# Two pairs of column tiles per block of the contraction in a one-core hybrid decoder step, with a ring of six accumulators

## The chip, the cores and the metric

One of the eight cores of a Trainium2 chip runs the whole program. The metric is the device time of one execution in microseconds; a lower number is better. The kernel before takes 1270.36 us (median of three runs, 1267.73 to 1273.26).

## What is computed

One inference step of a two-layer decoder for 256 prompt tokens and 32 sample tokens (8 sequences of 4), 288 columns in all, with a width of 1024 (8 tiles of 128). Every sub-layer is sandwiched between two norms, and the weight products carry most of the work:

```python
def rmsnorm(x, w):
    y = xf * lax.rsqrt(jnp.mean(xf * xf, axis=-1, keepdims=True) + NORM_EPS)
    return (y * w)
def ffn_sublayer(x, pre_w, w_gate, w_up, w_down, post_w):
    h = rmsnorm(x, pre_w)
    y = (jax.nn.silu(h @ w_gate) * (h @ w_up)) @ w_down
    return x + rmsnorm(y, post_w)
```

Layer 0 mixes with a short convolution and block-sparse attention over a paged cache (h @ w_in, then y @ w_out), layer 1 with a state-space mixer (again w_in and w_out, with a convolution, a small dt product and a scan). Each mixer is followed by `ffn_sublayer`.

## The kernel before

**Layout.** Activations stand transposed: 8 tiles of 128 features by 288 columns (`X`, `Y`). A projection goes over pairs of output tiles, 256 weight columns each, called a unit. A unit is loaded into a ring of five buffers and then split into a higher part (ACT, `split` at L1215, a rounding copy, L1222) and a lower part (DVE, `split` at L1564, the difference, L1569), each in two halves of four blocks. The split weights stand in `WHL`, which has two buffers per stage, `i % 2` for unit i. The operand is split likewise: `hx[:, k, 0, :]` by ACT (`scaled`, L1213) and `hx[:, k, 1, :]` by DVE (`rest`, L1560 or L1558). A product of one 128-block is three matmuls on TensorE (PE), lines L715 to L717.

**Order on PE.** `project` (L697) takes a pair of tiles at a time into two accumulators. The first pair goes block by block (for each k both tiles), since the operand is still being made: `ready(k)` waits for block k. Later pairs go tile by tile. `after(pair)` puts the sums of squares of a norm (`sum_square`, L685, one fp32 matmul with ones) behind a pair: `ffn_square` (L769) all eight behind the first pair of gate-up and of the input projection, `squares` (L734) two at a time behind the pairs of an output projection. There are eight banks: four accumulators `acc` in a ring (`acc_open`, L669, waits until the tile four before is evicted), two for transposes (`trb`), two for scores and sums (`scb`).

**What is waited for.** A unit's split waits for `done[i-2]`, the full accumulators of the unit that had the buffer before. On ACT and DVE the splits stand at fixed places of the program, as `next_split(i)`, which splits unit i+2. ACT's `post_norm` (L1377) squares the evicted tiles, takes the root (L1210) and then splits the next unit; `pre_norm` (L1391) scales eight blocks, squares eight, and takes the next root. DVE's `post_norm` (L1909) evicts eight tiles (L1919, or L1917 in layer 1), takes the reciprocal (L1548), and then for each k scales Y (L1928), adds it to X (L1932) and writes the lower operand part of three blocks earlier; at k = 3 it splits a unit. DVE's `ffn` (L1938) starts with a reciprocal, evicts the two gate tiles (L1946), splits, evicts the two up tiles (L1949), and so on.

**The stages**, in time: input projection and attention (to about 328 us), output projection of layer 0, gate-up (22 pairs), down projection, input projection of layer 1 (two pairs, the dt product at L1006, then 18 pairs with the convolutions on DVE), the scan, output projection of layer 1, gate-up, down projection, the last transposes. Ahead of the first output projection two small transposes go through both `trb` banks and are copied out to `coT_a`, by ACT (L1375) and by DVE (L1907).

## Time and profile before

| | |
|---|---|
| Median of three runs | 1270.36 us (1267.73 to 1273.26) |
| The profiled execution | 1266.44 us |
| Its span in the profile | 1264.7 us, granted TensorE clock 0.918 on average |
| PE busy | 1133.6 us (90%), 8699 matmuls |
| Weight loads of PE busy | 1007.6 us (80%) |
| DVE busy | 759.8 us (60%) |
| ACT busy | 464.0 us (37%) |
| GpSimd busy | 46.1 us (4%) |
| HBM | 162 GB/s over the span |

All times in the text are microseconds from the start of the span of this one execution. Matmuls overlap: a row shows one with 0.29 us, while the next starts 0.13 us later, so rates are read from starts and counts. A number in square brackets at the end of a timeline's row is how long the engine sat idle before the row, with what ended the wait. The granted clock is a share of 2.4 GHz; the clock has two levels, 1.2 and 2.4 GHz, and a number between 0.5 and 1 is a mixture over the stretch.

### The profile page before, as it was taken

To read this page: it belongs to the slowest core of one execution; us is meant where nothing else is said; L and a number is where in the kernel's file an instruction comes from. 1 tells how busy PE (TensorE), PEld (TensorE's weight loads), DVE (VectorE), ACT (ScalarE), POOL (GpSimd) and SP (SyncE) were. 2 spreads that over 40 slices of the span, in tenths; PEclk is the share of its full clock that TensorE was granted. 3 is DMA by queue.
4 is the path that set the end of the run, shared out by engine and by line. 5 is a ranking of instruction groups with operands and counts; after the bars stand their busy time and mean duration, and the time that the engine had idled before them with its cause. 6 is when DMAs were issued, how large, how long until landed. Compare 5 with 4: busy or idle time off the path is not lost.

```text
span 1264.7 us, 21721 instructions
## 1 busy us (share of the span) xinstructions
PE 1133.6 (90%) x8699; PEld 1007.6 (80%) x8699; DVE 759.8 (60%) x1544; ACT 464.0 (37%) x742; POOL 46.1 (4%) x90
## 2 busy tenths in 40 slices
PE   5999999688779999998997997879978979999997
PEld 4898788333579999997797995656657969999995
DVE  3454677453465666535789884787756356666444
ACT  3332334211344444433463433431115344444431
POOL 3003100000000000000000010110000000000000
PEclk9899999787789999999898996887867989999998
DMA  9361999999643554454244540880003425554411
GB/s 288 101 200 51 347 350 344 347 348 292 201 127 109 166 166 159 158 177 134 67 136 131 167 134 1 256 295 9 17 1 100 156 78 166 167 166 159 151 59 38
DMA packets 194103, 206.18 MB, mean 163 GB/s; under 512 B 8232, under 2 KB 186621, under 8 KB 193951
## 3 DMA queue, kind: packets, MB, share of 16 engines
q1 hardware_dynamic: 172626, 177.49, 44.5%
q10 hardware_dynamic: 17904, 16.30, 4.1%
q0 software_dynamic: 3472, 10.99, 2.8%
q8 instruction: 69, 1.13, 0.4%
q14 instruction: 32, 0.26, 0.1%
HBM read 192.59 MB, written 12.17 MB: 162 GB/s over the span
## 4 chain that ended last, share of the span: by engine, by line
PE 78%; DVE 12%; DMA 4%; ACT 2%; issue 1%; ACTq 1%; SPq 1%; POOL 1%; DVEq 0%; POOLq 0%
PE acc L715 18%; PE acc L717 18%; PE acc L716 18%; PE scb L691 3%; PE scb L936 2%; DVE WHL L1569 2%; PE acc L1153 2%; PE trb L804 2%; DVE Z L2174 2%; PE acc L804 1%; DMA Z<-in_cache_k_dram 1%; PE scb L825 1%; SPq L497 1%; DMA ring<-in_state_ssm_dram 1%; DVE Y L1928 1%
## 5 line engine op out<-in xcount | busy, mean ns | idle before, releaser
L1222 ACT ACTIVATE WHL<-ring 128x1024 fp32r<-128x1024 f32 x224 | 221.2, 1036 | 360.5 <-PE acc L717 360.5
L1569 DVE TENSOR_TENSOR WHL<-ring,WHL 128x1024 fp32r<-128x1024 f32 x224 | 259.9, 1202 | 115.9 <-ACT WHL L1222 115.9
L715 PE MATMUL acc<-HX,WHL 128*128 128x288 f32 x928 | 282.9, 305 | 32.6 <-DVE HX L1560 19.0
L716 PE MATMUL acc<-HX,WHL 128*128 128x288 f32 x928 | 279.1, 301 | 0.0
L717 PE MATMUL acc<-HX,WHL 128*128 128x288 f32 x928 | 278.4, 300 | 0.0
L715 PEld LDWEIGHTS acc<-HX,WHL 128*128 128x128 f32 x928 | 180.0, 194 | 35.9 <-issue 31.6
L716 PEld LDWEIGHTS acc<-HX,WHL 128*128 128x128 f32 x928 | 181.6, 196 | 0.3
L717 PEld LDWEIGHTS acc<-HX,WHL 128*128 128x128 f32 x928 | 181.0, 195 | 0.0
L715 PE MATMUL acc<-G,WHL 128*128 128x288 f32 x480 | 145.3, 303 | 12.3 <-DVE G L1560 7.7
L716 PE MATMUL acc<-G,WHL 128*128 128x288 f32 x480 | 143.4, 299 | 0.0
L717 PE MATMUL acc<-G,WHL 128*128 128x288 f32 x480 | 143.1, 298 | 0.0
L715 PE MATMUL acc<-HID,WHL 128*128 128x288 f32 x352 | 104.8, 298 | 0.0
L716 PE MATMUL acc<-HID,WHL 128*128 128x288 f32 x352 | 103.6, 294 | 0.0
L717 PE MATMUL acc<-HID,WHL 128*128 128x288 f32 x352 | 103.4, 294 | 0.0
L715 PEld LDWEIGHTS acc<-G,WHL 128*128 128x128 f32 x480 | 92.1, 192 | 13.9 <-issue 8.9
L716 PEld LDWEIGHTS acc<-G,WHL 128*128 128x128 f32 x480 | 92.9, 194 | 0.2
L717 PEld LDWEIGHTS acc<-G,WHL 128*128 128x128 f32 x480 | 92.8, 193 | 0.0
L716 PEld LDWEIGHTS acc<-HID,WHL 128*128 128x128 f32 x352 | 66.5, 189 | 0.2
L717 PEld LDWEIGHTS acc<-HID,WHL 128*128 128x128 f32 x352 | 66.4, 189 | 0.0
L715 PEld LDWEIGHTS acc<-HID,WHL 128*128 128x128 f32 x352 | 66.0, 187 | 0.2
L1949 DVE TENSOR_TENSOR Z<-acc,RR 128x288 f32<-128x288 f32 x44 | 20.0, 454 | 50.1 <-PE acc L717 50.1
L2132 DVE SCALAR_TENSOR_TENSOR ring<-ring,dec,acc 128x128 f32<-128x128 f32 x128 | 34.6, 343 | 20.0 <-PE acc L1066 18.9
(344 smaller groups left out, 1548.5 us busy)
## 6 DMA issues: line engine op xcount, KB each, us to landing
ring<-in_l_w_in_dram SPq DMA_DIRECT2D x32, 1024.0 KB, 5.3
Z<-in_cache_k_dram SPq DMA_DIRECT2D x100, 256.0 KB, 6.4
ring<-in_l_ffn_gate_dram SPq DMA_DIRECT2D x22, 1024.0 KB, 5.2
ring<-in_l_ffn_up_dram SPq DMA_DIRECT2D x22, 1024.0 KB, 5.3
ring<-in_l_ffn_down_dram SPq DMA_DIRECT2D x16, 1024.0 KB, 5.2
Z<-in_cache_v_dram SPq DMA_DIRECT2D x60, 256.0 KB, 6.8
ring<-in_l_w_out_dram SPq DMA_DIRECT2D x12, 1024.0 KB, 7.7
ring<-in_cache_v_dram SPq DMA_DIRECT2D x36, 256.0 KB, 7.7
```

The source lines that it names most:

```text
L691: pe.matmul(stat[:, 0:NT], ones[:, :], SQ[:, n_sq[0] % 4, :], start=(count == 0), stop=(count == total - 1)).then_inc(sq_used, 1)
L715: pe.matmul(out, w[:, 0, at:at + P], rhs[:, k, 0, :], start=(k == 0), stop=False)
L716: pe.matmul(out, w[:, 0, at:at + P], rhs[:, k, 1, :], start=False, stop=False)
L717: last = pe.matmul(out, w[:, 1, at:at + P], rhs[:, k, 0, :], start=False, stop=(k == kdim - 1))
L804: last = pe.transpose(TURNED[q][jp][:, hh * P:(hh + 1) * P], kv[:, s, 4 * q + hh, 2 * jp:2 * jp + 2, :].rearrange("p j d -> p (j d)"), ide ...
L936: last = pe.matmul(bank[j * QT:(j + 1) * QT, :], S[:, b, s, j * QT:(j + 1) * QT], (kv2 if IN_KV2[b] else kv)[:, s, :, j, :], start=(s == 0 ...
L1153: pe.matmul(bank[rows, t * P:(t + 1) * P], XDT[:, gp, t, cols], SEG[:, hh, t * P:(t + 1) * P], start=True, stop=True)
L1222: act.activation(WHL[part_of[i]][:, i % 2, 0, half], ring[:, u % R, half], ACT.Copy).then_inc(w_hi, 1)
L1569: dve.tensor_tensor(w[:, i % 2, 1, half], ring[:, unit_of[i] % R, half], w[:, i % 2, 0, half], ALU.subtract).then_inc(w_lo, 1)
L1949: free(dve.tensor_tensor(us[:, r, :], take()[:, 0:NT], RR[:, :], ALU.mult))
L2132: last = dve.scalar_tensor_tensor(st[:, k, :], st[:, k, :], dec[:, k, b:b + 1], bank[:, hh * NST:(hh + 1) * NST], ALU.mult, ALU.add)
L2174: last = dve.tensor_scalar(SEG[0:rows, hh, cols], bank[0:rows, cols], tc[0:rows, t, AC + h:AC + h + 1], 0.0, ALU.subtract, ALU.min)
```

## The change

**Blocks of four tiles.** `project` gets an argument `together`. With it the first two pairs go together: for each block k all four tiles, 12 matmuls, and then `between(k)`. It is used for the output projection of layer 0 (nothing between), gate-up of both layers and the first two pairs of the input projection of layer 1 (there `input_squares` puts the sum for block k-1 behind block k). Both units must be split before the block gets far, since tiles 2 and 3 belong to the second.

**A ring of six.** In the projection stages the two `trb` banks join the accumulators; `BANK_OF` and `LAST_IN` give each tile its bank and the tile that had it before. In front of the uses of `trb` on either side PE gets waits.

**ACT and DVE.** `pre_norm` squares each block right after scaling it. `next_split` at the end of `post_norm` stands before the root (ACT) and before the reciprocal (DVE).

```diff
+        ring4, ring6 = acc, acc + trb
+        BANK_OF, LAST_IN = [], []
+        for first, last, banks in ((0, ACC_OUT0, ring4), (ACC_OUT0, ACC_SSD, ring6), (ACC_SSD, ACC_OUT1, ring4), (ACC_OUT1, ACC_END, ring6)):
+            for n in range(first, last):
+                bank = banks[(n - first) % len(banks)]
+                LAST_IN.append(max((m for m in range(n) if BANK_OF[m] is bank), default=None))
+                BANK_OF.append(bank)
...
             def acc_open():
                 n = n_acc[0]
                 n_acc[0] += 1
-                if n >= 4:
-                    pe.wait_ge(acc_free, n - 3)
-                return acc[n % 4]
+                if LAST_IN[n] is not None:
+                    pe.wait_ge(acc_free, LAST_IN[n] + 1)
+                return BANK_OF[n]
...
+            def project_together(i, rhs, ready, between):
+
+                banks = [acc_open() for _ in range(4)]
+                for k in range(KD):
+                    ready(k)
+                    for t in range(4):
+                        u, tile = i + t // 2, t % 2
+                        if tile == 0 and k % 4 == 0:
+                            pe.wait_ge(*lo[u][k // 4])
+                        last = tile_pass(u, banks[t][:, 0:NT], tile, k, k * UC + tile * P, rhs, k == 0, k == KD - 1)
+                        if k == KD - 1:
+                            last.then_inc(acc_full, 1)
+                    if between:
+                        between(k)
...
-                for pair in range(tiles // 2):
+                if together:
+                    project_together(i, rhs, ready, together)
+                    i += 2
+                for pair in range(2 if together else 0, tiles // 2):
...
+            def input_squares(k):
+
+                if k:
+                    sum_square((k - 1, KD))
+                if k == KD - 1:
+                    sum_square((k, KD))
...
-            out_project(N_OUT0, KD, HX1, hx_ready(KD))
+            for sem_tr in (tr_act, tr_dve):
+                pe.wait_ge(sem_tr, (TR_COA + 2) // 2)
+            out_project(N_OUT0, KD, HX1, hx_ready(KD), together=lambda k: None)
 
             def ffn(i, hx, base, hid, hid_base):
-                project(i, 2 * FM, KD, hx, hx_ready(base), after=ffn_square)
+                project(i, 2 * FM, KD, hx, hx_ready(base), together=input_squares)
...
-            project(N_IN1, 2 * DT_POS, KD, HX1, hx_ready(3 * KD), after=ffn_square)
+            project(N_IN1, 2 * DT_POS, KD, HX1, hx_ready(3 * KD), together=input_squares)
...
                 if n < 2:
-                    pe.wait_ge(tr_act if n == 0 else tr_dve, TR_CO // 2)
+                    pe.wait_ge(acc_free, ACC_SSD)
...
+            for sem_tr in (tr_act, tr_dve):
+                pe.wait_ge(sem_tr, TR_Y // 2)
             out_project(N_OUT1, CX, G1, hx_ready(4 * KD))
             ffn(N_GU1, G1, 4 * KD + CX, HID[1], FM)
...
+            pe.wait_ge(acc_free, ACC_END)
...
                     for r in range(2):
                         act.wait_ge(acc_free, first_acc + k + r + 1)
                         square(Y[:, k + r, :])
+                next_split(i)
                 root(D)
-                next_split(i)
...
                     scaled(hx, k, col + k)
-                for k in range(KD):
                     square(X[:, k, :])
                 root(D)
...
+                next_split(i)
                 reciprocal_root()
...
-                    if k == 3:
-                        next_split(i)
```

Three places show the new order. The first is DVE at the end of the output projection of layer 0 (Y is the evicted tile, RR the reciprocal, HX the operand of gate-up, WHL the split weights). Before:

```order
L1919 COPY Y<-acc 128x288 [waits acc_full] x2
L1548 RECIPROCAL RR<-RT 128x288 [waits rt_made]
L1928 SCALAR_TENSOR_TENSOR Y<-Y,par,RR 128x288 [waits acc_free,r_made]
L1928 SCALAR_TENSOR_TENSOR Y<-Y,par,RR 128x288
L1932 TENSOR_TENSOR X<-X,Y 128x288 [waits vch]
L1928 SCALAR_TENSOR_TENSOR Y<-Y,par,RR 128x288
L1932 TENSOR_TENSOR X<-X,Y 128x288 [waits vch]
L1928 SCALAR_TENSOR_TENSOR Y<-Y,par,RR 128x288
L1932 TENSOR_TENSOR X<-X,Y 128x288 [waits vch]
L1560 SCALAR_TENSOR_TENSOR HX<-X,par,HX 128x288 [waits hx_hi]
L1569 TENSOR_TENSOR WHL<-ring,WHL 128x1024 [waits w_hi] x2
```

and now, where the same instructions have the line numbers of the changed kernel:

```order
L1962 COPY Y<-acc 128x288 [waits acc_full] x2
L1612 TENSOR_TENSOR WHL<-ring,WHL 128x1024 [waits w_hi] x2
L1591 RECIPROCAL RR<-RT 128x288 [waits rt_made]
L1972 SCALAR_TENSOR_TENSOR Y<-Y,par,RR 128x288 [waits acc_free,r_made]
L1972 SCALAR_TENSOR_TENSOR Y<-Y,par,RR 128x288
```

The two weight halves moved from behind the first operand block to ahead of the reciprocal. Further on, ahead of the third pair of gate-up, DVE's order did not move; it is now (Z holds the evicted gate and up tiles):

```order
L1591 RECIPROCAL RR<-RT 128x288 [waits rt_made]
L1988 TENSOR_TENSOR Z<-acc,RR 128x288 [waits acc_full,r_made]
L1988 TENSOR_TENSOR Z<-acc,RR 128x288 [waits acc_full]
L1612 TENSOR_TENSOR WHL<-ring,WHL 128x1024 [waits w_hi] x2
L1991 TENSOR_TENSOR Z<-trb,RR 128x288 [waits acc_full] x2
```

The second place is PE at the same gate-up, at the end of what runs ahead of the tile-by-tile pairs (acc and trb with their numbers, scb0 the sums). Before, the last block of the first pair, the eight sums, and the second pair:

```order
L717 MATMUL acc1<-HX1,WHL1 128x288
L715 MATMUL acc2<-HX1,WHL1 128x288
L716 MATMUL acc2<-HX1,WHL1 128x288
L717 MATMUL acc2<-HX1,WHL1 128x288
L691 MATMUL scb0<-SQ,ones 128x288 [waits sq_made,rt_made]
L691 MATMUL scb0<-SQ,ones 128x288 [waits sq_made] x7
L715 MATMUL acc3<-HX1,WHL1 128x288 [waits w_lo,acc_free]
```

and now the last block of the four tiles, the last two sums, and the third pair:

```order
L713 MATMUL acc3<-HX1,WHL1 128x288
L711 MATMUL trb0<-HX1,WHL1 128x288
L712 MATMUL trb0<-HX1,WHL1 128x288
L713 MATMUL trb0<-HX1,WHL1 128x288
L711 MATMUL trb1<-HX1,WHL1 128x288
L712 MATMUL trb1<-HX1,WHL1 128x288
L713 MATMUL trb1<-HX1,WHL1 128x288
L703 MATMUL scb0<-SQ,ones 128x288 [waits sq_made] x2
L751 MATMUL acc0<-HX1,WHL1 128x288 [waits w_lo,acc_free]
```

Behind the sums now stands the third pair, with its wait for the lower weights, where the second pair stood. The third place is PE at the start of the output projection of layer 0. Before:

```order
L986 MATMUL trb1<-ident,co_a 18x128
L715 MATMUL acc1<-HX1,WHL1 128x288 [waits w_lo,hx_made,acc_free]
L716 MATMUL acc1<-HX1,WHL1 128x288
L717 MATMUL acc1<-HX1,WHL1 128x288
L715 MATMUL acc2<-HX1,WHL1 128x288
```

and now:

```order
L1025 MATMUL trb1<-ident,co_a 18x128
L711 MATMUL acc0<-HX1,WHL1 128x288 [waits acc_free,hx_made,w_lo,tr_dve,tr_act]
L712 MATMUL acc0<-HX1,WHL1 128x288
L713 MATMUL acc0<-HX1,WHL1 128x288
L711 MATMUL acc1<-HX1,WHL1 128x288
L712 MATMUL acc1<-HX1,WHL1 128x288
L713 MATMUL acc1<-HX1,WHL1 128x288
L711 MATMUL acc2<-HX1,WHL1 128x288 [waits w_lo]
```

The first matmul has two more waits, for the copies out of both transpose banks, and the third tile one for the second unit.

## Rows read from the trace of the kernel before

**Rows 1.** Groups by line: engine, operation, names, count | busy us, mean ns | idle before, releasers

```profile
L715 PE MATMUL acc<-HX,WHL 128*128 128x288 f32 x928 | 282.9, 305 | 32.6 <-DVE HX L1560 19.0 <-DVE WHL L1569 13.7
...
L715 PE MATMUL acc<-G,WHL 128*128 128x288 f32 x480 | 145.3, 303 | 12.3 <-DVE G L1560 7.7 <-DVE G L1558 2.6 <-DVE WHL L1569 2.0
```

**Rows 2.** Stretches: length, busy of PE, PEld, DVE, ACT, POOL, clock, DMA, GB/s

```profile
371.00:382.00 11.00, 9.37 (x49) 9.02 (x50) 8.51 (x18) 4.01 (x9) 0.00 (x0) 0.66 0.32 95
...
393.00:519.00 126.00, 126.00 (x955) 126.00 (x955) 78.21 (x119) 52.79 (x80) 0.00 (x0) 1.00 0.53 168
```

**Rows 3.** Timeline of PE, output projection to gate-up of layer 0 (start, duration)

```profile
362.67 2.10 PE L691 MATMUL scb<-SQ,ones 128*128 128x288 f32 x8
370.82 0.58 PE L715 MATMUL acc<-HX,WHL 128*128 128x288 f32 x1 [6.05 <-DVE HX L1560]
...
374.22 0.61 PE L715 MATMUL acc<-HX,WHL 128*128 128x288 f32 x1 [1.63 <-DVE HX L1560]
...
378.62 0.29 PE L715 MATMUL acc<-HX,WHL 128*128 128x288 f32 x1
```

**Rows 4.** Chain of waits in order of time: the sums behind the first gate-up pair

```profile
381.98 3.88 PE scb L691 x16
```

**Rows 5.** Timeline of DVE in the same stretch

```profile
365.34 1.95 DVE L1548 RECIPROCAL RR<-RT 128x288 f32<-128x288 f32 x1 [2.01 <-ACT RT L1210]
...
370.59 2.35 DVE L1569 TENSOR_TENSOR WHL<-ring,WHL 128x1024 fp32r<-128x1024 f32 x2
...
374.88 0.51 DVE L1560 SCALAR_TENSOR_TENSOR HX<-X,par,HX 128x288 fp32r<-128x288 f32 x1
...
376.11 0.51 DVE L1560 SCALAR_TENSOR_TENSOR HX<-X,par,HX 128x288 fp32r<-128x288 f32 x1
...
386.43 1.95 DVE L1548 RECIPROCAL RR<-RT 128x288 f32<-128x288 f32 x1 [6.93 <-ACT RT L1210]
...
389.16 2.35 DVE L1569 TENSOR_TENSOR WHL<-ring,WHL 128x1024 fp32r<-128x1024 f32 x2
```

**Rows 6.** Timeline of ACT in the same stretch

```profile
363.36 0.44 ACT L1202 ACTIVATE SQ<-Y 128x288 f32<-128x288 f32 x1 [2.73 <-DVE Y L1919]
364.81 0.50 ACT L1210 ACTIVATE RT<-scb,eps 128x288 f32<-128x288 f32 x1 [1.00 <-PE scb L691]
365.21 1.99 ACT L1222 ACTIVATE WHL<-ring 128x1024 fp32r<-128x1024 f32 x2
368.68 0.54 ACT L1213 ACTIVATE HX<-X,par 128x288 fp32r<-128x288 f32 x1 [1.48 <-DVE X L1932]
```

**Rows 7.** Timeline of DVE and PE, start of the output projection of layer 0

```profile
331.83 4.63 DVE L1569 TENSOR_TENSOR WHL<-ring,WHL 128x1024 fp32r<-128x1024 f32 x4 [0.17 <-ACT WHL L1222]
...
333.32 0.58 PE L715 MATMUL acc<-HX,WHL 128*128 128x288 f32 x1 [5.32 <-DVE WHL L1569]
...
336.50 0.41 DVE L1543 COPY coT_a<-trb 18x256 f32<-18x256 f32 x1
```

**Rows 8.** Timeline of PE, start of the output projection of layer 1: two gaps

```profile
959.87 0.37 PE L715 MATMUL acc<-G,WHL 128*128 128x288 f32 x1 [2.04 <-DVE WHL L1569]
...
963.44 0.61 PE L715 MATMUL acc<-G,WHL 128*128 128x288 f32 x1 [2.55 <-DVE G L1558]
```

**Rows 9.** Timelines of DVE and PE, input projection of layer 1

```profile
614.78 1.95 DVE L1548 RECIPROCAL RR<-RT 128x288 f32<-128x288 f32 x1 [7.13 <-ACT RT L1210]
...
634.67 0.85 DVE L2065 TENSOR_TENSOR Z<-acc,RR 128x288 f32<-128x288 f32 x2 [1.52 <-PE acc L717]
636.22 2.36 DVE L1569 TENSOR_TENSOR WHL<-ring,WHL 128x1024 fp32r<-128x1024 f32 x2 [0.69 <-ACT WHL L1222]
...
620.51 7.95 PE L1006 MATMUL acc<-HX,wdt 128*32 128x288 f32 x32
...
675.44 0.58 PE L715 MATMUL acc<-HX,WHL 128*128 128x288 f32 x1 [7.63 <-DVE WHL L1569]
```

More of the change, by code:

```diff
@@ L438, in hybrid_decoder_kernel @@
         ACC_DOWN1 = ACC_GU1 + 2 * FM
+        ACC_END = ACC_DOWN1 + KD
+        ring4, ring6 = acc, acc + trb
[5 more added lines that the diff above has]
+                BANK_OF.append(bank)
         done, used, unit_of = [], 0, []
@@ L695, in sum_square, with tile_pass, project @@
                     n_norm[0] += 1
-            def project(i, tiles, kdim, rhs, ready, after=None):
+            def tile_pass(i, out, tile, k, at, rhs, first, last):
+                w = WHL[part_of[i]][:, i % 2, :, :]
+                pe.matmul(out, w[:, 0, at:at + P], rhs[:, k, 0, :], start=first, stop=False)
+                pe.matmul(out, w[:, 0, at:at + P], rhs[:, k, 1, :], start=False, stop=False)
+                return pe.matmul(out, w[:, 1, at:at + P], rhs[:, k, 0, :], start=False, stop=last)
+            def project_together(i, rhs, ready, between):
[11 more added lines that the diff above has]
+                        between(k)
+            def project(i, tiles, kdim, rhs, ready, after=None, together=None):
                 kparts = -(-kdim // KD)
-                for pair in range(tiles // 2):
+                if together:
+                    project_together(i, rhs, ready, together)
+                    i += 2
+                for pair in range(2 if together else 0, tiles // 2):
                     banks = [acc_open(), acc_open()]
@@ L728, in hx_ready, with out_project @@
                 return lambda k: pe.wait_ge(hx_made, base + k + 1)
-            def out_project(i, kdim, rhs, ready):
+            def out_project(i, kdim, rhs, ready, together=None):
                 done = [0]
@@ L737, in squares @@
                         done[0] += 1
-                project(i, KD, kdim, rhs, ready, after=squares)
+                project(i, KD, kdim, rhs, ready, after=squares, together=together)
                 while done[0] < KD:
@@ L767, in turn_histories, with after_first @@
                     last.then_inc(tr_full, 1)
-            def ffn_square(pair):
+            def input_squares(k):
[3 more added lines that the diff above has]
+                    sum_square((k, KD))
+            def after_first(pair):
                 if pair == 0:
@@ L773, in ffn_square @@
                         sum_square((k, KD))
-            def after_first(pair):
-                ffn_square(pair)
                 if pair == 1:
@@ L1525, in take @@
                 dve.wait_ge(acc_full, n + 1)
-                return acc[n % 4]
+                return BANK_OF[n]
             def free(ins):
```

## The prediction

> **What bounds the kernel now.** I read the groups of instructions first, for what TensorE (PE) waits on, then the busy time by stretches, then the timelines of the three engines at the hand-over from one projection to the next, where the change acts.
>
> The projections are PE's. In the gate-up stretch PE is busy for all 126.00 us with 955 matmuls, 0.132 us each, at a granted clock of 1.00 (2.4 GHz) [rows 2]. A pair of column tiles is 48 matmuls, 6.34 us, and whatever stops PE there is paid in full. What stops it stands in the groups: before its line L715 it sat idle for 32.6 us on HX operands and 12.3 us on G operands, and the releasers are DVE's lower halves of the operand (L1560, L1558) and of the weights (L1569) [rows 1]. No release of an accumulator is among them.
>
> The hand-over from the output projection of layer 0 to its gate-up stands for three like it (before gate-up in both layers, before the input projection of layer 1). Call T = 362.67 us the end of the last output tile, where the last sums of squares begin [rows 3]. VectorE's (DVE's) reciprocal runs from T+2.67, and PE starts at 370.82, T+8.15, when the first lower operand half is there [rows 3, 5]. Right behind that half, from 370.59, DVE spends 2.35 us on two weight halves, so PE does its first block's six matmuls and then waits 1.63 us more, until 374.22 [rows 3, 5]. From then on DVE delivers a block every 1.23 us (374.88, 376.11) [rows 5]. PE is at half clock meanwhile: 18 starts from 374.22 to 378.62, 0.244 us apart, then 0.13 [rows 3]; the stretch has a granted clock of 0.66, a mixture of 1.2 and 2.4 GHz [rows 2]. The first pair ends at 381.98, eight sums of squares take 3.88 us (0.485 each), the second pair runs from 385.86 to 392.2 [rows 2, 4], and the third pair follows at once, at T+29.5. It can, because during the second pair DVE does the reciprocal (386.43) and the weights of the third pair (from 389.16) [rows 5]. **This cover is what the change gives up.**
>
> **The change, part by part.**
>
> *Two pairs in one block (gate-up twice, input projection of layer 1).* The same 96 matmuls and 8 sums, in another order. ScalarE (ACT) now writes the higher weight halves ahead of the root: they start behind the last square (363.36 plus 0.44) and take 1.99 us, to T+3.1, and the root that stood at 364.81 comes behind them [rows 6]. DVE's two lower halves follow them by half a unit and end at about T+4.5; only then does the reciprocal start, 1.8 us later than before. So PE starts at T+10.0. From there DVE's 1.23 us a block and ACT's 0.54 + 0.44 us a block [rows 6] are below PE's 12 matmuls (1.58 us at full clock, 2.9 at half) plus one sum, and PE doesn't stop: 18 matmuls at 0.244 (4.4), 78 at 0.132 (10.3), 8 sums (3.9), together 18.6, to T+28.6. Before, the same work ended at T+29.5: **a gain of 0.9 us.** It is small because 1.8 us of what the block saves go to the later reciprocal.
>
> *What is late next: the weights of the third pair.* There are two weight buffers, and the block holds both until its last matmuls. The unit for the third pair can be split only then, and DVE's program puts the reciprocal and two evictions ahead of it. From the end of the sums to the reciprocal it is 0.57 us (385.86 to 386.43), from there to the split 2.73 (to 389.16), half a unit takes 1.18, and PE follows a finished half by 0.3 us (331.83 plus a quarter of 4.63, then 333.32) [rows 4, 5, 7]. That is T+33.3: **PE idles 4.7 us**, where it had no gap. After it the clock counts. A gap of 2.04 us left PE at full speed (its first matmul takes 0.37 us), one of 2.55 us was followed by a slow one (0.61 us) [rows 8]; 4.7 lies on the slow side, so I take 18 matmuls at half clock once more, 18 x 0.112 = 2.0 us, with 0 and 3 as ends. Net for a gate-up: 33.3 - 29.5 + 2.0 = **+5.7 us, twice 11.5.** Nothing hides it: PE is the bound for the 126 us behind it [rows 2].
>
> *The input projection of layer 1.* Here the gap has a cover: the dt product, 7.95 us of PE without split weights, follows the block [rows 9]. But DVE's own stream starts later: the reciprocal behind the block moves from T+23.8 (386.43 above; here it stood at 614.78) to T+29.1, 5.3 us. DVE carries the convolutions behind it and has little slack: it waited 1.52 us for PE at 634.67 and 0.69 for ACT at 636.22, and then PE waits for DVE, 7.63 us at 675.44 [rows 9]. So 5.3 - 2.2 = **+3.1 us**, ends 0 and 5.3.
>
> *The output projection of layer 0.* PE now waits for both copies out of the two transpose banks. DVE's copy stands behind the four weight halves, at 336.50, and takes 0.41; PE had started at 333.32 [rows 7], so it starts at 337.2, **+3.8**. Queued behind that wait on PE is the whole projection. With both units then split the block doesn't stop. Its third pair needs a new split, which may begin when the second tile ends, 0.8 us ahead of the block's end: 1.0 (ACT) and 1.2 (DVE) and some 0.4 of hand-over make a gap of 1.8 us, short enough to keep the clock by the 2.04 us row. Two sums (0.97) move behind the last tile, where ACT's higher halves (to T+3.1) cover them. 3.8 + 1.8 - 1.0 = **+4.7.**
>
> *Ring of six accumulators.* By the rows it gives back nothing by itself, since no wait of PE ends on an eviction [rows 1]; it keeps the third pair from waiting for the late reciprocal, which the gap hides anyway. The page Perfetto Trace Analysis of the Trainium skill (Optimization Strategy) holds that a gap repeating on the engine that should be saturated can mean too little SBUF or PSUM for the next tile; by it the ring would take away gaps of PE, and the sum would be the third rival's below instead of +19.2. The trace disagrees: the releasers are operands and weights.
>
> *At nothing:* the waits ahead of the state turns, of the second output projection and of the last transposes, since the copies and evictions they name end long before, or the transposes wait for later results anyway. The last norm has no next unit to split. SP's weight loads are each freed by the lower halves of a unit five before; they shift with them by a few us, and four more units at 6.34 us each lie between, so no load is late. GpSimd's queue holds nothing that moves.
>
> **Sum:** 4.7 + 5.7 + 3.1 + 5.7 = +19.2 us. The profiled execution took 1266.4 us (span 1264.7), so 1285.6; it is 3.9 below the median of the runs shown, 1270.4, on which it would be 1289.6. I forecast **1287**. Ends: 2.9 + 3.0 + 0 + 3.0 = +9 us (no gap at the output projection, no clock loss and a somewhat larger gain at the gate-ups, all of DVE's delay absorbed), which is 1275; and 5.7 + 7.5 + 5.3 + 7.5 = +26 on the median, 1296.
>
> **The rivals.**
>
> 1. *The third pair's weights are there in time.* Mechanism: the low half of the third unit lands during the block's last sums, so PE has no gap and keeps its clock. Then a gate-up gains 0.9, the output projection costs 3.8 - 1.0, the input projection 3.1: +4.1, 1270.5 on the profiled execution, 1274.5 on the median: no change. It decides at one point: DVE must finish a half before T+28.6. For it: ACT's half can be done by then. Against it: DVE's order, reciprocal and two evictions first, and the root waits for the last sum. 0.08.
>
> 2. *The gap of 4.7 us doesn't lower the clock* (what PE did in the block keeps it up). 19.2 - 4.0 = +15.2, 1282 to 1286: still slower, inside the range. It shares the forecast's sign. 0.15.
>
> 3. *PE lacks accumulators.* If the three gaps of 1.63 us (the same row stands before each of the three blocks) and the one of 7.63 us came from banks not evicted, six banks would remove up to 12.5 us, and with the block's gain the time would be about 1255: faster. The page named above speaks for it; the releasers in [rows 1, 9], L1560 and L1569, speak against it. 0.03.
>
> **How the numbers follow.** The forecast has 0.74, rivals 0.15, 0.08 and 0.03. Slower by over 0.5% (6.4 us, about what a measurement of this kernel can tell from no change: the runs lie between 1267.7 and 1273.3) are the forecast and rival 2, less 0.02 for the low end of the sums: 0.87. Within 0.5%: rival 1 and those 0.02, 0.10. Faster: rival 3, 0.03. The range 1275 to 1297 holds the forecast's own ends and rival 2; it leaves out rivals 1 and 3 and some of the tails.
>
> **What would show it right or wrong.** Right: in both gate-ups a wait of PE of 4 to 5 us ahead of the third pair with DVE's WHL line as releaser, then some 18 starts 0.24 us apart; PE's start at the first output projection 3 to 4 us later behind the copy to coT_a; the reciprocal behind, not ahead of, two weight halves; the wait of 7.63 us in the input projection still there, about 3 us later. The blocks themselves should run without the wait of 1.63 us. Wrong: third pairs that follow without a gap, or a first pair plus second pair that end more than 3 us earlier after T than 29.5.

## The result and the profile after

The changed kernel takes 1290.03 us (median of four runs, 1289.19 to 1296.01) beside 1271.81 us (1267.73 to 1275.62) for the kernel before on the same chip: a ratio of 1.015, 95% interval [1.0108, 1.0193]. It is slower by 18.2 us; the forecast was 1287, the range 1275 to 1297.

| | before | after |
|---|---|---|
| The profiled execution | 1266.44 us | 1290.79 us |
| Span, mean granted clock | 1264.7 us, 0.918 | 1289.1 us, 0.913 |
| PE busy | 1133.6 us, 8699 matmuls | 1141.7 us, 8699 matmuls |

The groups of PE's first matmul of a product, by line and operand, stand against [rows 1]. The block of four has lines L711 to L713, the tile-by-tile pairs L751 to L753, and the output is `acc` or, now, `trb`:

```profile
L751 PE MATMUL acc<-HX,WHL 128*128 128x288 f32 x624 | 188.5, 302 | 10.7 <-DVE WHL L1612 7.1 <-DVE HX L1603 3.6
L751 PE MATMUL acc<-G,WHL 128*128 128x288 f32 x320 | 97.4, 304 | 9.1 <-DVE WHL L1612 6.5 <-DVE G L1601 2.6
L751 PE MATMUL trb<-HX,WHL 128*128 128x288 f32 x208 | 62.3, 300 | 10.6 <-DVE WHL L1612 10.6
L711 PE MATMUL acc<-HX,WHL 128*128 128x288 f32 x80 | 28.9, 361 | 24.3 <-DVE HX L1603 15.3 <-DVE coT_a L1586 9.0
L711 PE MATMUL acc<-G,WHL 128*128 128x288 f32 x16 | 6.7, 420 | 7.9 <-DVE G L1603 7.9
```

The idle time ahead of these lines was 32.6 + 12.3 = 44.9 us and is now 62.6: 17.7 us more, and DVE is named each time. PE's busy time is up by 8.1 us with the same number of matmuls: more of them ran at half clock or overlapped less.

The timeline of PE at the hand-over to gate-up of layer 0 (start, duration), answering to [rows 3]:

```profile
367.65 3.07 PE L703 MATMUL scb<-SQ,ones 128*128 128x288 f32 x12
378.15 0.58 PE L711 MATMUL acc<-HX,WHL 128*128 128x288 f32 x1 [7.43 <-DVE HX L1603]
...
395.56 1.13 PE L703 MATMUL scb<-SQ,ones 128*128 128x288 f32 x4
401.35 0.58 PE L751 MATMUL acc<-HX,WHL 128*128 128x288 f32 x1 [4.66 <-DVE WHL L1612]
...
405.80 0.32 PE L751 MATMUL acc<-HX,WHL 128*128 128x288 f32 x1
```

T is 367.65 here. The block runs without a stop from T+10.50 to T+29.04, where the last sums end; the wait of 1.63 us inside the first pair is gone. Then comes a wait of 4.66 us for lower weights that was not there, and behind it 18 matmuls start 0.24 us apart, up to 405.80. Layer 1 shows the same picture, with 23 such starts behind its wait:

```profile
1034.89 2.10 PE L703 MATMUL scb<-SQ,ones 128*128 128x288 f32 x8
1044.85 0.58 PE L711 MATMUL acc<-G,WHL 128*128 128x288 f32 x1 [7.86 <-DVE G L1603]
...
1063.30 1.13 PE L703 MATMUL scb<-SQ,ones 128*128 128x288 f32 x4
1069.09 0.58 PE L751 MATMUL acc<-G,WHL 128*128 128x288 f32 x1 [4.66 <-DVE WHL L1612]
```

ACT's higher halves for the third pair of layer 0, and DVE at the same place, answering to [rows 5]:

```profile
397.12 1.99 ACT L1266 ACTIVATE WHL<-ring 128x1024 fp32r<-128x1024 f32 x2
```

```profile
370.30 2.36 DVE L1612 TENSOR_TENSOR WHL<-ring,WHL 128x1024 fp32r<-128x1024 f32 x2 [2.00 <-ACT WHL L1266]
372.57 1.95 DVE L1591 RECIPROCAL RR<-RT 128x288 f32<-128x288 f32 x1
...
397.26 1.95 DVE L1591 RECIPROCAL RR<-RT 128x288 f32<-128x288 f32 x1 [7.89 <-ACT RT L1254]
399.25 0.82 DVE L1988 TENSOR_TENSOR Z<-acc,RR 128x288 f32<-128x288 f32 x2
399.99 2.35 DVE L1612 TENSOR_TENSOR WHL<-ring,WHL 128x1024 fp32r<-128x1024 f32 x2
```

The two weight halves stand ahead of the reciprocal, and the reciprocal and two evictions stand ahead of the third pair's weights. DVE sat idle for 7.89 us before that, but it could have used little of it: the block holds the weight buffer almost to its end. The delay behind the block, up to 399.99, is the order: ACT's root (396.73) stands ahead of its split, and DVE's reciprocal and two evictions ahead of its own. Experiment 2 measures it.

The windows of layer 0's first block and of the time after the gap (columns as in [rows 2]); the clock of 0.78 is what follows the gap, where before the change the stretch from 393 on had 1.00:

```profile
378.00:397.00 19.00, 18.54 (x112) 17.36 (x112) 6.73 (x16) 5.11 (x13) 0.00 (x0) 0.90 0.00 1
401.00:412.00 11.00, 10.65 (x65) 10.68 (x66) 7.58 (x13) 4.87 (x8) 0.00 (x0) 0.78 0.60 191
```

Last, the output projection of layer 0 and the input projection of layer 1 on PE, and the reciprocal behind the block there on DVE, answering to [rows 7, 9]:

```profile
337.74 0.58 PE L711 MATMUL acc<-HX,WHL 128*128 128x288 f32 x1 [9.01 <-DVE coT_a L1586]
353.85 0.40 PE L751 MATMUL trb<-HX,WHL 128*128 128x288 f32 x1 [1.68 <-DVE WHL L1612]
...
602.15 2.10 PE L703 MATMUL scb<-SQ,ones 128*128 128x288 f32 x8
...
631.93 1.95 DVE L1591 RECIPROCAL RR<-RT 128x288 f32<-128x288 f32 x1 [7.89 <-ACT RT L1254]
...
689.70 0.58 PE L751 MATMUL trb<-HX,WHL 128*128 128x288 f32 x1 [7.64 <-DVE WHL L1612]
```

**Where the time went.** The stretches between fixed events, in the two profiled executions. "Gate-up" runs from T to the first matmul of the down projection, "input" from its T to PE's restart behind the wait of 7.6 us, "output 0" from ACT's first operand copy (328.10, now 328.83) to T, "scan" from that restart to the first matmul of the output projection of layer 1.

The first matmul of the down projection of layer 0, before and after:

```profile
518.98 0.29 PE L715 MATMUL acc<-HID,WHL 128*128 128x288 f32 x1
```

```profile
530.37 0.30 PE L751 MATMUL trb<-HID,WHL 128*128 128x288 f32 x1
```

| stretch | before | after | difference |
|---|---|---|---|
| output 0 | 34.57 | 38.82 | +4.25 |
| gate-up, layer 0 | 156.31 | 162.72 | +6.4 |
| input, layer 1 | 84.63 | 87.55 | +2.9 |
| scan | 284.43 | 286.90 | +2.5 |
| gate-up, layer 1 | 156.29 | 163.84 | +7.55 |

The four that the prediction priced make 21.1 us. The rest of the 24.35 us between the two executions is the scan and a start of the output projection that is 0.7 us later; whether these belong to the change is asked below.

### The profile page after: what moved, and what is told of

Read it like the earlier page. It is cut to its first block, busy times and chain, and to the rows that moved or that the text cites. A ratio compares the mean times of both kernels' runs of the same rounds, so it can differ in the third digit from the quotient of the medians.

```text
span 1289.1 us, 21722 instructions
## 1 busy us (share of the span) xinstructions
PE 1141.7 (89%) x8699; PEld 1014.8 (79%) x8699; DVE 760.2 (59%) x1544; ACT 462.5 (36%) x742; POOL 46.2 (4%) x90
## 4 chain that ended last, share of the span: by engine, by line
PE 76%; DVE 14%; DMA 4%; ACT 2%; issue 2%; SPq 1%; ACTq 1%; POOL 1%; DVEq 0%; POOLq 0%
PE acc L751 11%; PE acc L753 11%; PE acc L752 11%; PE trb L751 5%; PE trb L753 5%; PE trb L752 5%; DVE WHL L1612 3%; PE scb L975 3%; PE scb L703 3%; DMA Z<-in_cache_k_dram 2%; PE acc L1194 2%; PE trb L843 2%; DVE Z L2216 1%; PE acc L843 1%; PE acc L711 1%
## 5 line engine op out<-in xcount | busy, mean ns | idle before, releaser
L751 PE MATMUL acc<-HX,WHL 128*128 128x288 f32 x624 | 188.5, 302 | 10.7 <-DVE WHL L1612 7.1
L752 PE MATMUL acc<-HX,WHL 128*128 128x288 f32 x624 | 186.6, 299 | 0.0
L753 PE MATMUL acc<-HX,WHL 128*128 128x288 f32 x624 | 186.2, 298 | 0.0
L751 PEld LDWEIGHTS acc<-HX,WHL 128*128 128x128 f32 x624 | 120.1, 192 | 12.1 <-issue 12.0
L752 PEld LDWEIGHTS acc<-HX,WHL 128*128 128x128 f32 x624 | 120.9, 194 | 0.1
L753 PEld LDWEIGHTS acc<-HX,WHL 128*128 128x128 f32 x624 | 120.7, 193 | 0.0
L751 PE MATMUL acc<-G,WHL 128*128 128x288 f32 x320 | 97.4, 304 | 9.1 <-DVE WHL L1612 6.5
L752 PE MATMUL acc<-G,WHL 128*128 128x288 f32 x320 | 96.5, 301 | 0.0
L753 PE MATMUL acc<-G,WHL 128*128 128x288 f32 x320 | 96.2, 301 | 0.0
L751 PE MATMUL trb<-HX,WHL 128*128 128x288 f32 x208 | 62.3, 300 | 10.6 <-DVE WHL L1612 10.6
L751 PEld LDWEIGHTS acc<-G,WHL 128*128 128x128 f32 x320 | 62.4, 195 | 10.2 <-issue 7.3
L752 PEld LDWEIGHTS acc<-G,WHL 128*128 128x128 f32 x320 | 62.7, 196 | 0.1
L753 PEld LDWEIGHTS acc<-G,WHL 128*128 128x128 f32 x320 | 62.7, 196 | 0.0
L752 PE MATMUL trb<-HX,WHL 128*128 128x288 f32 x208 | 61.8, 297 | 0.0
L753 PE MATMUL trb<-HX,WHL 128*128 128x288 f32 x208 | 61.6, 296 | 0.0
L751 PE MATMUL trb<-HID,WHL 128*128 128x288 f32 x176 | 52.4, 298 | 0.0
L751 PE MATMUL acc<-HID,WHL 128*128 128x288 f32 x176 | 52.4, 298 | 0.0
L752 PE MATMUL trb<-HID,WHL 128*128 128x288 f32 x176 | 51.8, 294 | 0.0
L752 PE MATMUL acc<-HID,WHL 128*128 128x288 f32 x176 | 51.7, 294 | 0.0
L753 PE MATMUL trb<-HID,WHL 128*128 128x288 f32 x176 | 51.7, 294 | 0.0
```

Of the source, the lines that this page charges most:

```text
L751: pe.matmul(out, w[:, 0, at:at + P], rhs[:, k, 0, :], start=(k == 0), stop=False)
L752: pe.matmul(out, w[:, 0, at:at + P], rhs[:, k, 1, :], start=False, stop=False)
L753: last = pe.matmul(out, w[:, 1, at:at + P], rhs[:, k, 0, :], start=False, stop=(k == kdim - 1))
```

## The experiments

My theory is that of the prediction: the block of four gives next to nothing by itself, and because it holds both weight buffers to its end, the third pair's weights are split too late; PE waits 4.7 us and then runs at half clock. Against it stand that the ring or the waits for the transposes cost the time, that the moved split does, or that the clock would have fallen anyway.

**1. Both gate-ups back to pairs**, with the eight sums and ACT's squares in their old places there; the rest as changed.

```diff
...
-                project(i, 2 * FM, KD, hx, hx_ready(base), together=input_squares)
+                project(i, 2 * FM, KD, hx, hx_ready(base), after=ffn_square)
...
```

> The change without its blocks of four tiles in the two gate-ups (pairs one after the other again, the eight sums behind the first pair; ring of six, moved weight halves, output and input projection as changed). Weights theory (the loss of a gate-up is the gap ahead of the third pair plus the slow clock behind it): both gaps of 4.66 us vanish, PE runs through from the first pair to the last, each gate-up 6 to 7 us shorter, 12 to 14 us off the changed kernel, so about 1277. Late-start theory (the loss is the reciprocal behind two weight halves, 1.8 us each): these stay, so no more than 2 us off, about 1288. Accumulator theory (PE lacks evicted banks): pairs need fewer banks at once, a few us off at most.

1278.28 us, ratio to before 1.0058 [1.0036, 1.008]. The gate-up stretches are 156.02 and 156.13 us, as before the change. So the blocks of four cost all of what the gate-ups lost. The moved split by itself costs nothing there: PE starts later (T+10.4, T+8.15 before), but no row of the first pair shows the wait of 1.63 us now, and the sums behind that pair start at T+18.9, where they started at T+19.15 before.

```profile
369.58 3.07 PE L703 MATMUL scb<-SQ,ones 128*128 128x288 f32 x12
379.98 0.58 PE L751 MATMUL acc<-HX,WHL 128*128 128x288 f32 x1 [7.33 <-DVE HX L1615]
388.44 3.80 PE L703 MATMUL scb<-SQ,ones 128*128 128x288 f32 x15
```

**2. The third pair's first unit split early**: ahead of the root on ACT, ahead of the reciprocal and the evictions on DVE. ACT's part comes first, then DVE's.

```diff
...
+                if ahead is not None:
+                    next_split(ahead)
                 root(D)
...
-            pre_norm(HX1, PN["ffn_pre0"], 0)
+            pre_norm(HX1, PN["ffn_pre0"], 0, True, N_GU0)
...
             def ffn(layer, i):
+                next_split(i)
                 reciprocal_root()
...
-                    next_split(i + 2 * pair)
+                    if pair:
+                        next_split(i + 2 * pair)
...
```

> The changed kernel with one step moved: in both gate-ups ACT's and DVE's split of the third pair's first unit stands ahead of the root, the reciprocal and the evictions. Weights theory: the gap ahead of the third pair shrinks from 4.66 to about 1.0 us (the unit is free 0.8 us before the block ends, two sums cover 1.0 us, one half on ACT 1.05 and on DVE 1.2), it is then short enough to keep the clock, 5.5 us less for each gate-up, about 11 us in all, 1279. Accumulator theory: evictions come 1.3 us later than in the changed kernel, so the gaps grow, 1290 to 1293. Late-start theory: no change, 1290.

1281.01 us, 1.0083 [1.0056, 1.011]. ACT's split, DVE's order and PE's gap:

```profile
392.91 2.00 ACT L1266 ACTIVATE WHL<-ring 128x1024 fp32r<-128x1024 f32 x2 [4.57 <-PE acc L713]
```

```profile
394.00 2.36 DVE L1619 TENSOR_TENSOR WHL<-ring,WHL 128x1024 fp32r<-128x1024 f32 x2 [6.74 <-ACT WHL L1266]
396.28 1.95 DVE L1598 RECIPROCAL RR<-RT 128x288 f32<-128x288 f32 x1
```

```profile
393.44 1.13 PE L703 MATMUL scb<-SQ,ones 128*128 128x288 f32 x4
395.37 0.37 PE L751 MATMUL acc<-HX,WHL 128*128 128x288 f32 x1 [0.80 <-DVE WHL L1619]
...
1059.91 0.37 PE L751 MATMUL acc<-G,WHL 128*128 128x288 f32 x1 [1.06 <-DVE WHL L1619]
```

The same pairs of 48 matmuls, the same buffers: only the place of one split in the programs of ACT and DVE differs, and the gaps go from 4.66 us to 0.80 and 1.06, with PE at full clock behind them. DVE's split starts at T+28.5, where it started at T+32.3. It can't start much earlier: ACT waits for the block to release the buffer (392.91, T+27.4), and DVE still sits idle for 6.74 us ahead of it. The stretches are 157.06 and 157.86 us, some 6 less than in the changed kernel. Most of the gap was the order on ACT and DVE, not their speed. Both engines' orders were changed at once, so the run doesn't part them. A third weight buffer, which would let the split start earlier still, was not tried.

**3. The copy to `coT_a` ahead of the operand and weight halves** on DVE, so that PE's new wait ends early.

```diff
...
             dve.wait_ge(mix_made, 2)
+            copy_transposed(TR_COA + 1, coT_a[0:2 + 2 * NB, 2 * P:4 * P], trb[1][0:2 + 2 * NB, 0:2 * P])
             for k in range(KD):
...
             split(N_OUT0 + 1)
-            copy_transposed(TR_COA + 1, coT_a[0:2 + 2 * NB, 2 * P:4 * P], trb[1][0:2 + 2 * NB, 0:2 * P])
...
```

> The changed kernel with DVE's copy out of the second transpose bank (coT_a) ahead of the operand and weight halves of the first output projection. If the wait for that copy delays PE by 3.7 us: PE starts near 334 instead of 337.7, does six matmuls, waits about 0.8 us for the first half of the second unit, and the stage ends 2 to 2.5 us earlier; 1288. If the second unit's weights are what counts: less than 1 us.

1286.84 us, 1.0131 [1.0107, 1.0155]. The copy runs at 331.23 and the first matmul waits for a weight half again, 5.20 us where it had been 9.01:

```profile
336.29 0.58 PE L711 MATMUL acc<-HX,WHL 128*128 128x288 f32 x1 [5.20 <-DVE WHL L1618]
338.47 0.61 PE L711 MATMUL acc<-HX,WHL 128*128 128x288 f32 x1 [0.40 <-DVE WHL L1618]
...
353.26 0.40 PE L751 MATMUL trb<-HX,WHL 128*128 128x288 f32 x1 [1.68 <-DVE WHL L1618]
```

Output 0 takes 35.87 us, 2.95 less than in the changed kernel and 1.3 more than before; the wait of 1.68 us ahead of the third pair stays.

**4. The ring of six alone**: the kernel before, everything in pairs, with six accumulators and the wait for the transposes at the fifth tile, the first in a `trb` bank.

```diff
...
-                if n >= 4:
-                    pe.wait_ge(acc_free, n - 3)
-                return acc[n % 4]
+                if n == ACC_OUT0 + 4:
+                    for sem_tr in (tr_act, tr_dve):
+                        pe.wait_ge(sem_tr, (TR_COA + 2) // 2)
+                if LAST_IN[n] is not None:
+                    pe.wait_ge(acc_free, LAST_IN[n] + 1)
+                return BANK_OF[n]
...
```

> The kernel before with nothing but the ring of six accumulators (pairs, sums, weight halves all in their old places; the wait for the transpose banks stands at the fifth tile). Weights theory: PE never waited for an eviction, so within 0.3% of the kernel before, 1270 to 1273, and the same five gaps of PE. Accumulator theory: the gaps of 1.6 and 7.6 us shrink, 5 to 12 us less, 1260 to 1266.

1272.26 us, 1.0016 [1.0, 1.0031]. The waits of [rows 3] and the long one of [rows 9] are there to 0.03 us:

```profile
373.56 0.58 PE L754 MATMUL acc<-HX,WHL 128*128 128x288 f32 x1 [6.04 <-DVE HX L1616]
376.97 0.61 PE L754 MATMUL acc<-HX,WHL 128*128 128x288 f32 x1 [1.63 <-DVE HX L1616]
...
678.55 0.58 PE L754 MATMUL trb<-HX,WHL 128*128 128x288 f32 x1 [7.60 <-DVE WHL L1625]
```

None of these waits of PE was for an accumulator, so two more of them remove none.

**5. Experiment 2, and the last four sums behind the block** instead of between its blocks, to cover what is left of the gap.

```diff
...
-                if k:
+                if 1 <= k <= KD // 2:
                     sum_square((k - 1, KD))
                 if k == KD - 1:
-                    sum_square((k, KD))
+                    for later in range(KD // 2, KD):
+                        sum_square((later, KD))
...
```

> The changed kernel with the split of the third pair's first unit ahead of the reciprocal (as in the run before that moved it) and, besides, the last four sums of squares behind the block instead of between its blocks: 1.94 us of PE's work to cover the split. Weights theory: the gap ahead of the third pair, 0.8 to 1.1 us with the split moved alone, closes altogether; another 1 us off each gate-up, 1279. Accumulator theory: no change against the split moved alone, 1281.

1278.02 us, 1.0057 [1.0036, 1.0078]. PE has no gap ahead of the third pair: in the window from 380 to 400 us of layer 0 it is busy throughout.

```profile
380.00:400.00 20.00, 20.00 (x130) 19.02 (x129) 9.16 (x15) 7.24 (x12) 0.00 (x0) 0.93 0.04 8
```

The stretches are 156.45 and 156.74 us. Against the pairs' 156.3 this is no gain either: with its gap closed, a block of four that starts at half clock is worth as much as two pairs here.

**6. The gap filled**: the changed kernel with six fp32 matmuls on constants behind the block, into a bank that nobody reads then. They leave no result behind.

```diff
...
+                if i in (N_GU0, N_GU1):
+                    for _ in range(6):
+                        pe.matmul(scb[1][:, 0:3 * P], ones[:, :], tri3[:, :, :].rearrange("p a b -> p (a b)"), start=True, stop=True)
...
```

> The changed kernel with six matmuls of ones into an unused bank between the block and the third pair of both gate-ups; they leave no result behind. The gap ahead of the third pair in useful work stays at 4.7 us. If part of the loss is the clock: the third pair starts at full clock (0.13 us from start to start instead of 0.24 for 18 of them), 2.0 us less for each gate-up, 4 us in all, 1286. If the clock cost nothing: 1290. If the six take longer than the gap: 1291 to 1293.

1284.78 us, 1.0104 [1.0074, 1.0135].

```profile
397.98 4.03 PE L731 MATMUL scb<-tri,ones 128*128 128x384 f32 x12
402.80 0.37 PE L754 MATMUL acc<-HX,WHL 128*128 128x288 f32 x1 [0.79 <-DVE WHL L1621]
```

```profile
402.00:412.00 10.00, 9.21 (x71) 9.23 (x71) 8.61 (x14) 5.89 (x10) 0.00 (x0) 1.00 0.67 203
```

The third pair comes no earlier than without them (at T+34.1 and T+34.25, which is 0.4 and 0.05 us later), but at a clock of 1.00 where it had 0.78. The stretches fall by 1.7 and 2.6 us, to 161.06 and 161.28. Without the later start that is 2.0 and 2.6 us, the clock's term measured by itself; I had put it at 2.0 for each.

**7. The input projection of layer 1 back to pairs**, the rest as changed (the edit of experiment 1, on the call with `N_IN1` and the norm ahead of it).

> The changed kernel with the input projection of layer 1 alone put back to pairs, the eight sums behind the first pair and its squares behind all eight blocks of the norm; the rest as changed. My account prices this stage at 2.9 us (87.55 us from the end of the last output tile to PE's restart after its long wait, against 84.63 before), so I expect that stretch at about 84.7 us and the time at about 1287 us, against 1290 for the whole change. Rival (the stage is longer because the sums and the splits sit elsewhere for the whole program, not because of its block of four): the stretch stays at 87.5 and the time at 1290.

1288.38 us, 1.0147 [1.0127, 1.0168]. The stretch takes 84.09 us, 3.5 less than in the changed kernel and about what it was, so the block makes this stage's loss. In the time only 1.6 us of it show beside the changed kernel's 1290.03 us; the intervals of the two ratios are wider than the difference.

**8. What the runs pointed to, together**: blocks of four for the gate-ups alone, with the early split of experiment 2 and the sums of experiment 5; pairs in the output projection of layer 0 and the input projection; the wait for the transposes at the fifth tile; and 11 matmuls on constants in PE's wait of some 8 us behind each of three output projections.

```diff
...
                     squares(1)
+                if i != N_DOWN1:
+                    for _ in range(11):
+                        pe.matmul(scb[1][:, 0:3 * P], ones[:, :], tri3[:, :, :].rearrange("p a b -> p (a b)"), start=True, stop=True)
...
```

> A version from what was seen: blocks of four tiles in the gate-ups alone, with the split of the third pair ahead of the reciprocal and the last four sums behind the block; pairs as before in the output and the input projection; the wait for the transpose banks at the fifth tile; and eleven matmuls of ones into an unused bank behind the last sums of the output projections of both layers and of the first down projection, where PE waits 8 us for its operand. If the clock holds through these: each gate-up 2.5 to 3 us shorter than in the kernel before (the block at full clock from its start, no gap), the input projection about 1 us, 6 to 7 us in all: 1264. If the filling doesn't keep the clock: 1270, as before.

**1264.52 us** (12 runs), 0.9949 [0.9927, 0.9971]: faster than both kernels.

```profile
362.17 7.26 PE L783 MATMUL scb<-tri,ones 128*128 128x384 f32 x22
370.20 0.37 PE L714 MATMUL acc<-HX,WHL 128*128 128x288 f32 x1 [0.77 <-DVE HX L1621]
```

```profile
370.00:390.00 20.00, 19.80 (x135) 18.85 (x136) 11.12 (x20) 8.68 (x16) 0.00 (x0) 1.00 0.04 7
```

The block starts at full clock and keeps it. The gate-ups take 153.86 and 154.11 us, the input projection 83.29, output 0 34.92: 2.45, 2.18 and 1.34 us less than before and 0.35 more, together -5.6, and the medians differ by 5.5 (beside 1270.03 for the kernel before). Experiment 5 has the same gate-ups without the matmuls on constants, 156.45 and 156.74 us: 2.6 us more each. In layer 1 that is the clock at the block's start; in layer 0, 0.5 us of it are an earlier start (T+9.96 beside T+10.49). Whether pairs with the moved split would gain as much from them was not run for a gate-up; the input projection here is such a stage, and it takes 0.8 us less than without them (84.09 in experiment 7).

**9. The fillers on the pairs**: the kernel of experiment 4 with eight such matmuls at the three places and nothing else.

> The kernel before with the ring of six and eight matmuls of ones behind the last sums of the same three projections (5 us of the 6.05 us that PE waits there); pairs, sums and weight halves in their old places. If the slow clock behind the wait matters: the first pair then waits for DVE's blocks of 1.23 us instead, about 1.4 us less at each of three places, 4 us in all, 1266. If the clock doesn't matter: 1270 to 1272, as with the ring alone.

1269.54 us, 0.9992 [0.9976, 1.0008]: **a miss.** The rows tell why:

```profile
374.28 0.37 PE L754 MATMUL acc<-HX,WHL 128*128 128x288 f32 x1 [0.89 <-DVE HX L1619]
...
377.69 0.40 PE L754 MATMUL acc<-HX,WHL 128*128 128x288 f32 x1 [2.38 <-DVE HX L1619]
...
378.91 0.61 PE L754 MATMUL acc<-HX,WHL 128*128 128x288 f32 x1 [0.17 <-DVE HX L1619]
...
385.32 4.04 PE L706 MATMUL scb<-SQ,ones 128*128 128x288 f32 x16
```

The sums behind the first pair in the kernel before, where T is 362.67:

```profile
381.82 4.04 PE L691 MATMUL scb<-SQ,ones 128*128 128x288 f32 x16
```

The first six matmuls run at full clock, and then PE waits 2.38 us, since DVE's two weight halves still stand behind the first operand block in this order. From 378.91 on the clock is at half, up to 382.20, and the pair ends at T+19.2 as it did before. What the fillers (the matmuls on constants) gave, the wait took. With the wait in place the fillers alone give nothing; in experiment 8, where the split no longer stands there and the gate-ups go in blocks of four, they do.

**10 to 12. The scan**, asked with repeated profiles: the kernel before twice more, the changed kernel once more.

> The kernel before, profiled once more. The scan stage (from PE's restart after its long wait to the first matmul of the output projection of layer 1) took 284.4 us in the one profile of the kernel before and 286.3 to 289.5 in every kernel with the ring of six. If that is a difference from run to run, this profile shows a scan of 286 us or more; if the ring's wait ahead of the state's transposes makes it, it shows 284 to 285 again. The time is that of the kernel before, 1266 to 1276 us, either way.

> The kernel before, profiled a third time, for the same question as the profile ahead of it: a scan of 284 to 285 us in both speaks for the ring's wait, one of 286 or more in either for a difference from run to run.

> The changed kernel, profiled once more, beside the two profiles of the kernel before: its scan took 286.9 us. If the difference is from run to run, this one falls anywhere between 284 and 289.5; if it belongs to the change, at 286 or more. The stages that the account prices should come out as in its first profile within 0.5 us: 162.7 and 163.8 for the two gate-ups, 87.5 for the input projection of layer 1.

| stretch | before, three profiles | after, two profiles |
|---|---|---|
| output 0 | 34.57, 34.32, 34.72 | 38.82, 39.32 |
| gate-up, layer 0 | 156.31, 156.19, 156.39 | 162.72, 163.19 |
| input, layer 1 | 84.63, 84.61, 84.72 | 87.55, 87.58 |
| scan | 284.43, 284.37, 287.94 | 286.90, 283.96 |
| gate-up, layer 1 | 156.29, 156.30, 156.29 | 163.84, 163.66 |

The scan of the kernel before takes both 284.4 and 287.9 us, that of the changed kernel 286.9 and 284.0: both values occur with both, so the 2.5 us of the first two profiles can't be put down to the change. In the traces the new wait ahead of the state's transposes costs nothing: the first of them comes 96.4 to 96.5 us after PE's restart in the three profiles before and 96.2 us after it in both of the changed kernel. The long scans part from the short ones later (the transpose of `co_s` at 154.8, 154.8 and 156.3 us before, 156.0 and 154.4 after). The nine other kernels with the ring of six took 286.3 to 289.5, so the long scan came more often with it; why is not shown. The stretches that the prediction priced repeat within 0.5 us.

## Why the prediction was right, step by step

**What bounds the kernel.** PE, in the projections, with its waits on DVE's lower halves (and one on DVE's copy) and none on accumulators: the groups after show it, and experiment 4 shows that the ring gives nothing. The third rival, a kernel short of accumulators, is out. The page Perfetto Trace Analysis of the Trainium skill (Optimization Strategy) holds that a gap repeating on the engine that should be saturated can mean too little SBUF or PSUM for the next tile. For PSUM the runs disagree, since two more accumulators left PE's waits as they were (6.04, 1.63 and 7.60 us in experiment 4); the new gap of 4.66 us is nearer to the other half, since the block holds both weight buffers to its end.

**The gate-up, +5.7 forecast, +6.4 and +7.55 measured.** Its parts:

| term | forecast | layer 0 | layer 1 |
|---|---|---|---|
| PE's start behind T | 10.0 | 10.50 | 9.96 |
| the block with its sums | 18.6 | 18.54 | 19.58 |
| matmuls at half clock at the block's head | 18 | 15 | 24 |
| the gap | 4.7 | 4.66 | 4.66 |
| the third pair's start behind T | 33.3 | 33.70 | 34.20 |
| matmuls at half clock behind the gap | 18 | 18 | 23 |

The gap and its cause came out as worked out: experiment 1 shows that the block makes it, experiment 2 that most of it is the late split. Mis-sized was the term "a gain of 0.9 us", in two ways. In layer 0 PE starts 0.5 us later than I had it. I let ACT's weight halves start behind one square after the last eviction; there are two, since six sums now stand behind the last tile and the ring of four squares (`SQ`) is full until the first of them is done:

```profile
368.39 0.93 ACT L1246 ACTIVATE SQ<-Y 128x288 f32<-128x288 f32 x2 [5.16 <-DVE Y L1962]
369.22 1.99 ACT L1266 ACTIVATE WHL<-ring 128x1024 fp32r<-128x1024 f32 x2
371.12 0.48 ACT L1254 ACTIVATE RT<-scb,eps 128x288 f32<-128x288 f32 x1
```

In layer 1, whose output projection stays in pairs, the start is right, but 24 matmuls run at half clock at the block's head where I counted 18, and 23 behind the gap: 6 x 0.112 = 0.7 and 5 x 0.112 = 0.6 us more. So the block ends 0.5 us earlier than the two pairs did in layer 0 (without the gap the third pair could have started at T+28.9; before, it started at T+29.4) and no earlier in layer 1. The second rival, that the gap doesn't lower the clock, is out by the starts 0.24 us apart, and experiment 6 prices it. The first rival, weights in time, didn't come about, for the reasons given against it (DVE's order, and the root that waits for the last sum); experiment 5 builds it, and the gate-ups then take what they took before.

**The input projection, +3.1 forecast, +2.9 measured.** The reciprocal behind the block moved from T+24.0 to T+29.8, by 5.8 us where I had 5.3, and 2.9 of it was absorbed where I had 2.2. Experiment 7 shows the block as the cause; that the loss runs through the reciprocal was read from the trace and not tried by itself.

**The output projection of layer 0, +4.7 forecast, +4.25 measured.** From ACT's first operand copy PE starts 3.7 us later (forecast 3.8), the gap ahead of the third pair is 1.68 (1.8), and the remainder, 1.1 us saved, is put down to the two sums (1.0) without a run of its own. Experiment 3 takes back 2.95 us by moving one copy of 0.41.

**At nothing.** The waits ahead of the state's transposes and of the second output projection: the first state's transpose comes no later after PE's restart than before, and the repeated profiles leave no cost that could be told from the scan's own spread of 3.6 us.

**The sum.** +19.2 forecast on the profiled execution, 21.1 measured in these stages, of which the two gate-ups are 2.6 too low and the other two 0.6 too high. The medians differ by 18.2 us (14 to 25 us by the interval of the ratio), so the time by itself doesn't tell 19.2 from 21.1; the scan's spread is 3.6 us, and the start of output 0, behind the attention, lies at 328.10, 332.10 and 330.89 us in the three profiles of the kernel before. That 1287 came within 3 us of 1290.03 is in part luck: I took it between two starting values 3.9 us apart, and the gate-ups were too low.

## What to carry to other kernels

Before two steps are joined into a larger block, ask which buffers it holds to its end and who must refill them: with two weight buffers, a block that uses both turns hidden splitting into a gap, and it grows by whatever the engines that split have first in their programs. A split or copy moved ahead of a reciprocal in a queue delays all that the reciprocal feeds; price the move at every place, and look at the engines' order before their speed. Matmuls whose result nobody reads can keep TensorE at full clock through a known wait; here that paid where the work behind it ran on, and gave nothing where that work was interrupted for 2.38 us.

## What the runs showed of the hardware

- The number of matmuls at half clock behind a gap is not fixed: 15 at the head of the first block (378.15 to 381.88) and 18 behind the gap of 4.66 us in layer 0, 24 and 23 at the same places in layer 1, with waits of 7.43, 4.66, 7.86 and 4.66 us ahead of them.
- In experiment 9 the clock fell not at the wait but after it: six matmuls at full clock, a wait of 2.38 us, six more at full clock, and only then the half.
- Single waits of up to 1.68 us left PE at full clock in the rows shown here that follow work at full clock (0.77, 0.79, 0.80, 0.89, 1.06, 1.68). The one exception is the wait of 0.17 us in experiment 9, six matmuls behind the one of 2.38 us.
- An fp32 matmul of 384 columns on constants takes 0.66 us (11 in 7.26), and PE behind such work is at full clock in experiments 6, 8 and 9 (first matmul 0.37 us), as behind the projection's own.
